# A decoder layer on eight cores: an input projection in two passes, and ada vectors made by TensorE

## The chip, the cores and the metric

The kernel runs as one program on all eight cores of one Trainium2 chip. [...] The transfers of a core run on 16 DMA engines. The metric is the device time of the slowest core, in microseconds (us).

## The reference

One layer of a transformer with 512 tokens and width 1024, all in float32:

```python
ada = silu(c) @ w_ada + b_ada                   # c: one vector; six vectors of 1024
sh1, sc1, g1, sh2, sc2, g2 = split(ada, 6)
h = rmsnorm(x, norm1_g) * (1 + sc1) + sh1
z = h @ w_in + b_in                             # one projection for both head groups
mq, mk, mv, mo, mi, mf, aq, ak, av, iq, ik, iw = split(z)
mq, mk = silu(causal_conv(mq)), silu(causal_conv(mk))        # 4 taps, 4 heads of 128
hm = headnorm(mlstm(mq, mk, mv, mi, mf)) * sigmoid(mo)       # decays from the gates mi, mf
score = sum over 8 index heads of relu(iq @ ik.T) * iw       # causal
ha = headnorm(attention(aq, ak, av) over the 128 best keys of each query)   # 8 heads of 64
x = x + g1 * (concat(hm, ha) @ w_out)
h2 = rmsnorm(x, norm2_g) * (1 + sc2) + sh2
x = x + g2 * peer(h2)    # 8 heads x 16 experts per token, out of 128*128, rows u and v gathered
return rmsnorm(x, final_g)
```

`setup_inputs` draws the weights and scales the five norm vectors by constant factors.

## The kernel before

Each core owns 64 tokens as queries and as output rows, and sees all 512 tokens as keys; it computes keys and values for all of them itself and exchanges nothing with other cores. Width 1024 lies as eight blocks (`kb`) of 128 partitions. The work of each engine is written out by hand, in order, as one program for each engine; semaphores join them. No scheduler moves anything: what stands behind a waiting instruction on its engine waits too. So does what stands behind a waiting load in SyncE's queue.

The stages, in the order of the program:

- *First norm.* SyncE loads `x`, transposed. VectorE makes `sc1` and `sh1` from 512 KB blocks of the ada weights: each `ada_sum` (L814) multiplies a block by `silu(c)`, laid over all partitions, and sums it to one column. 16 of them make `sc1` and `sh1` and eight more `g1`. Then `scaled` is x by the scale, ScalarE makes `hs_hi` (rounded to the fp32r format) and `h_own` (the own tokens), VectorE the remainder `hs_lo` (L869).
- *Projection.* For each of the eight blocks one tile of weights `wa` (1792 columns: 1024 for the attention and index queries, 128 for the index and attention keys `ia`, 512 for the mLSTM keys, 128 `misc`). The queries are two float32 matmuls with `h_own` (L1252, bank 0). The other six tiles of 128 columns are products of three fp32r matmuls each, high by high, high by low and low by high (L1205 to L1207, `three`), so ScalarE makes `wa_hi` (L598) and VectorE `wa_lo` (L873) of each tile. All banks are complete only after block 7.
- *Index and selection.* `qa` is turned back (L887); four index products (L1272), relu, weighted sum, head sum (L1325, the last of them before the value products); then 16 rounds of MAX8 (L927) and replacement (L929) on the `score` row of each query, written as `best_keys`, mark the 128 best keys.
- *Own queries and output gates*: eight steps each (L1279, L1286) on `wqo` tiles; *values*: eight `value_product`s of 12 fp32r matmuls (L1205 to L1207 with `wv_hi` and `wv_lo`; `value_low`, POOL, L498). The convolutions of keys (`conv_keys`, `taps`) and of queries (`conv_queries`, `qtap`) run on GpSimd. Their results are `zk` and `qc` (L679).
- *Attention*: `logits`, `masked` (L971), exponentials, transposes `prob_tr` (L1356), `values`; *mLSTM*: `keys_with_queries` (L1374) times `decay` (L962, L965), then a product with the values.
- *Late ada vectors.* `sc2` and `sh2` come from TensorE: `ada_product` (L1403), 16 blocks of four matmuls of 256 columns in column groups of 32 rows. The late blocks come from SBUF regions `ada_raw`, `ada_side` and `ada_wide`, which other tensors use before.
- *Output projection* (`project`, L1390), second norm, PEER routing, then expert rows by indirect transfers (GpSimd, L559) into a ring of 12 slots of 8 KB per partition (`ring`, `ring_more`); VectorE forms a dot product for each (L1174), TensorE adds the value halves up (L1548).

SyncE's queue fixes the order of all loads: `x`, ada blocks and `wa` tiles by turns, `wqo`, `wv`, `wout`, then late ada blocks. Three waits of it matter here: all `a_done` ahead of the first late ada block, `ada_used` for all 24 sums ahead of late block 0, and `v_done` (all value products) ahead of the blocks in `ada_wide`, behind which come `wq`, the sub-keys, `x_own` and `wg2`.

## Time and profile before

| what | value |
| --- | --- |
| median of three runs | 395.2 us (394.36 to 397.53) |
| the profiled execution | 395.2 us; span 393.4 us (cores 385.2 to 393.4) |
| TensorE busy | 293.8 us, 75% |
| VectorE busy | 237.1 us, 60% |
| ScalarE busy | 147.4 us, 37% |
| GpSimd busy | 109.7 us, 28% |
| transfers | 117.82 MB, mean 300 GB/s; 67.11 MB of it in the software queue (gathers), 50.35 MB in the hardware queue |
| sizes of one load | `x` 512 KB, `wa` 896 KB, ada block 512 KB, `wqo` 512 KB, `wv` 256 KB, `wq` and `wg` 1024 KB |

The span is the profiled time of the slowest core. What it lacks to the execution's time, 1.8 us, lies around the program. The busy times of the engines overlap, so none of them is the time; which of them sets it in each stage has to be read from stretches of the trace. The trace counts a matmul of float32 operands as two records and an fp32r matmul as one: an own-query step of four matmuls stands there as x8.

### The profile page before, as it was taken

What the parts mean: (1) busy time and instruction counts of PE and PEld (TensorE: products, weight loads), DVE (VectorE), ACT (ScalarE), POOL (GpSimd) and SP (SyncE); (2) the same over time, 40 slices, a digit from 0 to 9 for tenths busy, and PEclk for the clock granted to TensorE, in tenths of its full rate; (3) what the DMA queues carried; (4) which work ended last, traced back from release to release, by engine and by line L of the source; (5) the groups of instructions that cost most, each with busy time, mean ns of one, the idle gap of its engine ahead of it and who ended that gap; (6) DMA issues with size and microseconds to landing.
All of it is one profiled execution on the core that took longest, in us unless ns stands there. A gap on an engine that the chain in (4) does not pass through costs nothing.

```text
span 393.4 us, 4533 instructions; the slowest of 8 cores (385.2 to 393.4 us)
## 1 busy us (share of the span) xinstructions
PE 293.8 (75%) x1531; PEld 182.9 (47%) x1531; DVE 237.1 (60%) x554; ACT 147.4 (37%) x370; POOL 109.7 (28%) x109
## 2 busy tenths in 40 slices
PE   5779999899979999998465967529756174666664
PEld 1647666657756667678353523215222042222222
DVE  2679883887998613369279743694346943433342
ACT  1533323456935624022065532333233332223223
POOL 2000000224696000005514554406532064240000
PEclk9997999957978769999588668959965586555555
DMA  7999999999980595997999999999999999999990
GB/s 189 308 346 294 316 336 341 355 305 335 335 289 1 145 374 103 316 333 262 280 343 342 341 343 338 348 345 344 297 336 343 345 341 344 339 337 343 316 305 31
DMA packets 22491, 117.82 MB, mean 300 GB/s; under 512 B 3522, under 2 KB 3522, under 8 KB 12994
## 3 DMA queue, kind: packets, MB, share of 16 engines
q0 software_dynamic: 9504, 67.11, 50.6%
q1 hardware_dynamic: 12818, 50.35, 39.4%
q8 instruction: 12, 0.20, 0.2%
q10 hardware_dynamic: 146, 0.07, 0.1%
q14 instruction: 11, 0.09, 0.1%
HBM read 117.26 MB, written 0.26 MB: 299 GB/s over the span
## 4 chain that ended last, share of the span: by engine, by line
DMA 36%; PE 30%; DVE 15%; ACT 5%; POOL 5%; issue 5%; another core or an unknown queue 3%; POOLq 0%; SPq 0%; DVEq 0%; ACTq 0%
DMA ring<-in_experts,expert 14%; DMA ring<-in_experts,half_row 8%; DMA ring_more<-in_experts,expert 7%; PE bank L1548 4%; DMA ada_early<-in_ada 4%; PE bank L1205 2%; PE bank L1403 2%; POOL taps L506 2%; DMA x<-in_x 2%; PE bank L1206 2%; PE bank L1207 2%; DMA wa_raw<-in_w_a 2%; PE bank L1390 2%; PE bank L1374 2%
## 5 line engine op out<-in xcount | busy, mean ns | idle before, releaser
L1548 PE MATMUL bank<-ring,diag 128*64 128x256 f32 x352 | 67.9, 525 | 46.7 <-ACT diag L788 45.4
L1174 DVE CUSTOM_DVE_ANT_0 dot_junk<-ring,h_tok 128x1024 f32<-128x1024 f32 x44 | 53.1, 1225 | 52.5 <-DMA ring<-in_experts,expert 50.2
L559 POOL DMA_INDIRECT ring<-in_experts,expert x42 | 49.1, 1168 | 102.6 <-PE bank L1548 50.3
L1548 PEld LDWEIGHTS bank<-ring,diag 128*64 128x64 f32 x352 | 35.4, 183 | 82.0 <-issue 78.5
L1548 PE MATMUL bank<-ring_more,diag 128*64 128x256 f32 x160 | 33.1, 548 | 26.3 <-ACT diag L788 26.3
L784 ACT ACTIVATE gelu<-dots 128x1 f32<-128x1 f32 x64 | 12.8, 200 | 87.1 <-DVE dots L1174 87.1
L1174 DVE CUSTOM_DVE_ANT_0 dot_junk<-ring_more,h_tok 128x1024 f32<-128x1024 f32 x20 | 24.2, 1224 | 25.6 <-DMA ring_more<-in_experts,expert 25.4
L1548 PEld LDWEIGHTS bank<-ring_more,diag 128*64 128x64 f32 x160 | 16.2, 190 | 43.7 <-issue 42.7
L498 POOL TENSOR_TENSOR wv_lo<-wv_raw,wv_hi 128x512 fp32r<-128x512 f32 x8 | 13.4, 1688 | 74.0 <-DVE ada_acc L814 72.0
L559 POOL DMA_INDIRECT ring_more<-in_experts,expert x20 | 20.8, 1039 | 39.3 <-PE bank L1548 31.6
L788 ACT ACTIVATE diag<-half_sum,coef 128x64 f32<-128x64 f32 x64 | 22.3, 348 | 11.6 <-PE bank L1548 9.2
L1205 PE MATMUL bank<-hs_hi,wa_hi 128*128 128x512 f32 x48 | 20.9, 436 | 2.9 <-DVE wa_lo L873 2.9
L1206 PE MATMUL bank<-hs_hi,wa_lo 128*128 128x512 f32 x48 | 19.8, 414 | 0.0
L1207 PE MATMUL bank<-hs_lo,wa_hi 128*128 128x512 f32 x48 | 19.7, 411 | 0.0
L785 ACT ACTIVATE coef<-gelu,gate 128x1 f32<-128x1 f32 x64 | 18.8, 294 | 2.1
L506 POOL TENSOR_TENSOR taps<-taps 128x511 f32<-128x511 f32 (+2 forms) x12 | 15.3, 1275 | 13.7 <-ACT taps L629 13.1
L1571 PE MATMUL bank<-wg,silu_rep 128*64 128x512 f32 x32 | 18.3, 669 | 0.0
L814 DVE CUSTOM_DVE_ANT_0 ada_raw<-ada_raw,silu_bc 128x1024 f32<-128x1024 f32 x12 | 17.2, 1454 | 0.4 <-DVE rstd L808 0.2
L1205 PE MATMUL bank<-wv_hi,hs_hi 128*128 128x512 f32 x32 | 15.5, 484 | 2.3 <-POOL wv_lo L498 2.3
L814 DVE CUSTOM_DVE_ANT_0 ada_early<-ada_early,silu_bc 128x1024 f32<-128x1024 f32 x12 | 14.4, 1222 | 1.5 <-DMA ada_early<-in_ada 1.5
L1205 PEld LDWEIGHTS bank<-hs_hi,wa_hi 128*128 128x128 f32 x48 | 9.7, 201 | 11.3 <-issue 6.6
L1206 PE MATMUL bank<-wv_hi,hs_lo 128*128 128x512 f32 x32 | 14.0, 439 | 0.0
(290 smaller groups left out, 523.9 us busy)
## 6 DMA issues: line engine op xcount, KB each, us to landing
ada_raw<-in_ada SPq DMA_DIRECT2D x18, 512.0 KB, 13.5
wa_raw<-in_w_a SPq DMA_DIRECT2D x8, 896.0 KB, 9.7
ada_early<-in_ada SPq DMA_DIRECT2D x12, 512.0 KB, 14.2
wqo_raw<-in_w_qo SPq DMA_DIRECT2D x8, 512.0 KB, 10.9
wout<-in_wout SPq DMA_DIRECT2D x4, 1024.0 KB, 13.0
wq<-in_wq SPq DMA_DIRECT2D x4, 1024.0 KB, 10.2
wg<-in_g SPq DMA_DIRECT2D x4, 1024.0 KB
ada_wide<-in_ada SPq DMA_DIRECT2D x3, 1024.0 KB, 10.4
```

What stands on the lines that cost most here:

```text
L498: pool.tensor_tensor(wv_lo[:, kb % WV_SLOTS, :], wv_raw[:, kb % WV_SLOTS, :], wv_hi[:, kb % WV_SLOTS, :].bitcast(fp32), ALU.subtract).then ...
L506: ins = pool.tensor_tensor(acc, acc, taps[:, c % 2, back, 0:T - back], ALU.add)
L559: pool.indirect_dma_start(out=ring_slot(n), out_offset=None, in_=experts, in_offset=bass.IndirectOffsetOnAxis(ap=expert[:, pair, k:k + 1], ...
L785: own.do(A(coef[:, n:n + 1], gelu[:, n:n + 1], ACT.Copy, scale=gate[:, pair, k:k + 1]))
L788: A(diag[:, n % 2, :], half_sum[:, 0:OWN], ACT.Copy, scale=coef[:, n:n + 1]).then_inc(S("diag"), 1)
L814: V.tensor_tensor_reduce(out=chunk, in0=chunk, in1=silu_bc[:, :], scale=1.0, scalar=0.0, op0=ALU.mult, op1=ALU.add, accum_out=ada_acc[:, n ...
L1174: V.tensor_tensor_reduce(out=dot_junk[:, n % 2, :], in0=ring_slot(n)[:, 0:D], in1=h2_tok[:, :], scale=1.0, scalar=0.0, op0=ALU.mult, op1=A ...
L1205: mm(dst, a_hi, b_hi, start=start, stop=False, skip_group_check=True)
L1206: mm(dst, a_lo, b_hi, start=False, stop=False, skip_group_check=True)
L1207: return mm(dst, a_hi, b_lo, start=False, stop=stop, skip_group_check=True)
L1548: ins = mm(y_bank[k][below(half), 0:D // 4], diag[:, n % 2, :], v[:, c], start=(n == 0), stop=(n == SLOTS - 1))
L1571: ins = mm(end_bank[0][below(k), :], silu_rep[:, kb, :], wg2[:, kb, c], start=(kb == 0), stop=False)
```

## The change

The first pass of the projection keeps only the queries and `ia` (1152 columns, `wa`); mLSTM keys, `misc` and attention keys become a second pass, `key_pass`, over tiles `wk` of 640 columns, with its own high and low parts. The gate columns move into `ia`. Index products, head sum and selection begin behind the first pass; `key_pass` 2 to 7 stands among and behind the index products. The `sc1` and `sh1` vectors are no longer VectorE's: `ada_vector` makes a row of each on TensorE (eight float32 matmuls of 256 columns in column groups), ScalarE copies it (`vector_line`), and `vector_columns` turns it into two columns with two one-column matmuls. Ada weights are loaded as 1 MB pairs of blocks. VectorE keeps the eight `g1` sums, later in its program. `conv_queries` and the convolution of the last key tile move from GpSimd to VectorE, and `keys_low` of four tiles to GpSimd. The logits use one bank, and the late ada products stand together.

```diff
+            def ada_vector(n):
+                pe.wait_ge(S(f"ada_in{n % ADA_SLOTS}"), 16 * (n // ADA_SLOTS + 1))
...
+                if n >= 2:
+                    pe.wait_ge(S("ada_line"), n - 1)
+                    pe.wait_ge(S("h_scaled"), n - 1)
+                chunk = ada_slot(n).rearrange("p (k c) -> p k c", k=KB)
+                for r in range(2):
+                    for g in range(4):
+                        kb = 4 * r + g
+                        ins = mm(vector_row(n)[32 * g:32 * g + 32, :], silu_c[:, kb:kb + 1].broadcast_to([P, 32]),
+                                 chunk[:, kb, :], start=(r == 0), stop=(r == 1), skip_group_check=True)
+                ins.then_inc(S("ada_mv"), 1)
+            def vector_columns(n):
+                pe.wait_ge(S("ada_line"), n + 1)
...
+                for a in range(2):
+                    ins = mm(vector_col(n, a), ada_line[:, n % 2, a * P:(a + 1) * P], pick1[:, 0:1], start=True, stop=True,
+                             skip_group_check=True)
+                ins.then_inc(S("ada_col"), 1)
...
-                for n, (b, c) in enumerate([(bank[1], IA), (bank[6], MISC)] + [(k_bank[c], MK + c * P) for c in range(M_HEADS)]):
-                    ins = three(b[:, :], hi(c), lo(c), hs_hi[:, kb, :], hs_lo[:, kb, :], first, last)
...
+                three(bank[1][:, :], ia_hi[:, kb % 2, :], ia_lo[:, kb % 2, :], hs_hi[:, kb, :], hs_lo[:, kb, :], first, last
+                      ).then_inc(S("p1_done"), 1)
+            def key_pass(k, begin=0, end=5):
+                pe.wait_ge(S("wk_low"), k + 1)
+                tiles = [(bank[6], K_MISC)] + [(k_bank[c], c * P) for c in range(M_HEADS)]
+                for b, c in tiles[begin:end]:
+                    ins = three(b[:, :], wk_hi[:, k % 2, c:c + P], wk_lo[:, k % 2, c:c + P], hs_hi[:, k, :], hs_lo[:, k, :],
+                                k == 0, k == KB - 1)
...
+            for kb in range(KB):
+                if kb + AHEAD < KB:
+                    ada_vector(kb + AHEAD)
+                first_pass(kb)
+                if kb + AHEAD < KB:
+                    vector_columns(kb + AHEAD)
+                if kb >= 5:
...
+                    if kb < 7:
+                        key_pass(kb - 5)
...
+            key_pass(2, 2, 5)
             pe.wait_ge(S("qa_ready"), 1)
-            pe.wait_ge(S("a_out"), 2)
-            for p in range(PAIRS):
-                index_product(p)
...
+            index_product(0)
+            index_product(1)
+            key_pass(3, 0, 2)
+            index_product(2)
+            index_product(3)
+            key_pass(3, 2, 5)
+            key_pass(4, 0, 1)
             pe.wait_ge(S("idx_added"), PAIRS)
-            mm(bank[0][:, :], half_sum[:, :], score[:, :], start=True, stop=True).then_inc(S("idx_sum"), 1)
+            mm(bank[0][:, :], half_sum[:, :], score[:, :], start=True, stop=True).then_inc(S("idx_dot"), 1)
+            key_pass(4, 1, 5)
+            key_pass(5)
+            key_pass(6)
+            key_pass(7)
...
+            value_product(4)
             turn_gates()
+            value_product(5)
+            logits(1)
             value_product(6)
-            logits(0)
-            gate_columns()
-            value_product(7)
-            logits(1)
             logits(2)
             keys_with_queries()
+            value_product(7)
+            logits(3)
```

Three places show how the rows of the engines move.

On TensorE, at the first block of the projection, before (`bank0` holds the queries, `bank1` the index keys, the other banks what is now the second pass):

```order
L1252 MATMUL bank0<-wa_raw_50,h_own_104 64x512 [waits h_own,wa_in0]
L1252 MATMUL bank0<-wa_raw_50,h_own_104 64x512
L1205 MATMUL bank1<-hs_hi_63,wa_hi_51 128x512 [waits wa_low,h_low]
L1206 MATMUL bank1<-hs_hi_63,wa_lo_52 128x512
L1207 MATMUL bank1<-hs_lo_64,wa_hi_51 128x512
L1205 MATMUL bank6<-hs_hi_63,wa_hi_51 128x512
...
L1205 MATMUL bank4<-hs_hi_63,wa_hi_51 128x512
L1206 MATMUL bank4<-hs_hi_63,wa_lo_52 128x512
L1207 MATMUL bank4<-hs_lo_64,wa_hi_51 128x512
```

The same place after the change (L1319 is `ada_vector`, L1329 `vector_columns`; `pick` is a column that adds the four column groups):

```order
L1319 MATMUL bank<-ada_early,silu_c 32x256 [waits h_scaled,ada_line,ada_in3]
L1319 MATMUL bank<-ada_early,silu_c 32x256 x7
L1361 MATMUL bank<-wa_raw,h_own 64x512 [waits h_own,wa_in0]
L1361 MATMUL bank<-wa_raw,h_own 64x512
L1290 MATMUL bank<-hs_hi,ia_hi 128x512 [waits wa_low,h_low]
L1291 MATMUL bank<-hs_hi,ia_lo 128x512
L1292 MATMUL bank<-hs_lo,ia_hi 128x512
L1329 MATMUL bank<-pick_142,ada_line 128x1 [waits ada_line]
L1329 MATMUL bank<-pick_142,ada_line 128x1
```

Of 18 fp32r matmuls three are left in a block, and an ada product with its own load and two semaphores stands ahead of it.

On VectorE, behind the last round of the selection, before (`zq` are the own queries ahead of the convolution):

```order
L957 TENSOR_SCALAR score<-score 128x512
L962 TENSOR_TENSOR decay<-wcol,bank 128x1024 [waits k_ready,wcol]
L965 TENSOR_SCALAR decay<-decay 128x1024 [waits dve_own]
L966 TENSOR_TENSOR score<-score,causal 128x512
L971 ISA prob,s_max<-bank,score 128x512 [waits logits,dve_own]
L971 ISA s_max 128x1
L973 TENSOR_SCALAR s_neg<-s_max 128x1 [waits dve_own]
```

The same place after the change (L1029 is `masked`, L866 `ada_sum` of `g1`; the first `masked` and two sums stand just ahead):

```order
L1029 ISA prob_a,s_max<-bank,score 128x512 [waits logits]
L1029 ISA s_max 128x1
L1031 TENSOR_SCALAR s_neg<-s_max 128x1 [waits dve_own]
L1039 TENSOR_TENSOR zq<-bank,cols 128x272 [waits qo_done]
L1042 TENSOR_TENSOR zq<-zq,valid_105 128x4x4 [waits dve_own]
L1046 TENSOR_TENSOR qtap<-zq,cols 128x256 [waits dve_own]
L1046 TENSOR_TENSOR qtap<-zq,cols 128x256 x3
L1050 TENSOR_TENSOR qtap<-qtap 128x256 [waits dve_own] x3
L1057 TENSOR_TENSOR decay<-wcol,bank 128x1024 [waits k_ready,wcol]
L1060 TENSOR_SCALAR decay<-decay 128x1024 [waits dve_own]
L1029 ISA prob_b,s_max<-bank,score 128x512 [waits logits]
...
L866 ISA ada_raw,ada_acc<-ada_raw,silu_bc 128x1024 [waits ada_in1]
```

The second `masked`, and with it the second logits, now stands ahead of the query path and of `decay`; the last two `g1` sums stand behind the third.

In SyncE's queue, around the late ada blocks, before:

```order
L358 DMA ada_raw<-in_ada 128x1024 [waits ada_used]
L380 DMA wv_raw<-in_w_v 128x512 [waits wv_low]
L388 DMA wout<-in_wout 128x2048
L374 DMA wqo_raw<-in_w_qo 128x1024 [waits qo_done]
L358 DMA ada_side<-in_ada 128x1024
L380 DMA wv_raw<-in_w_v 128x512 [waits wv_low]
L374 DMA wqo_raw<-in_w_qo 128x1024 [waits qo_done]
L358 DMA ada_raw<-in_ada 128x1024
L380 DMA wv_raw<-in_w_v 128x512 [waits wv_low]
L358 DMA ada_raw<-in_ada 128x1024 x2
L363 DMA ada_wide<-in_ada 128x2x1024 [waits v_done]
```

The same place after the change:

```order
L402 DMA wv_raw<-in_w_v 128x512 [waits wv_low] x2
L410 DMA wout<-in_wout 128x2048
L374 DMA ada_side<-in_ada 128x2048
L410 DMA wout<-in_wout 128x2048
L374 DMA ada_raw<-in_ada 128x2048 [waits ada_used]
L374 DMA ada_raw<-in_ada 128x2048
L374 DMA ada_wide<-in_ada 128x2048 [waits v_done]
L468 DMA wq<-in_wq 128x2048
```

The wait for all `g1` sums has moved from the middle of the `wqo` and `wv` loads to their end; the four blocks behind it are now two pairs.

## Rows read from the trace of the kernel before

**Rows 1.** Stretches: us; busy us of PE, PEld, DVE, ACT, POOL; PEclk; DMA share; GB/s.

```profile
79.00:93.00 14.00, 14.00 (x41) 8.04 (x41) 10.65 (x21) 7.51 (x13) 5.82 (x5) 0.51 0.99 315
117.00:133.00 16.00, 14.92 (x63) 9.78 (x62) 13.94 (x31) 10.08 (x18) 7.58 (x10) 0.90 0.03 7
133.00:144.00 11.00, 11.00 (x69) 8.41 (x68) 2.23 (x5) 3.13 (x9) 0.42 (x1) 0.53 1.00 341
152.00:158.00 6.00, 6.00 (x89) 4.18 (x87) 0.89 (x2) 0.62 (x2) 0.00 (x0) 1.00 0.20 44
158.00:200.00 42.00, 33.95 (x289) 27.11 (x292) 22.48 (x90) 8.34 (x26) 10.76 (x12) 0.88 0.93 302
200.00:380.00 180.00, 108.81 (x552) 54.28 (x552) 101.21 (x253) 62.83 (x204) 63.07 (x55) 0.69 0.99 337
```

**Rows 2.** The chain that ended last: start, us, what.

```profile
29.39 0.43 PE bank L1206
...
352.76 30.91 DMA ring<-in_experts,half_row
```

**Rows 3.** Timeline of TensorE up to the end of the projection.

```profile
12.04 1.87 PE L1218 MATMUL bank<-ones,x_sq 128*128 128x1 f32 x8 [2.73 <-DVE x_sq L841]
...
25.42 1.08 PE L1252 MATMUL bank<-wa_raw,h_own 128*64 128x512 f32 x4 [0.56 <-ACT h_own L606]
...
74.20 1.00 PE L1279 MATMUL bank<-h_own,wqo_raw 128*128 128x68 f32 x8
```

**Rows 4.** Timeline of TensorE behind it, to the output projection.

```profile
76.43 4.95 PE L1272 MATMUL bank<-ia,qa 64*128 64x512 f32 x8 [0.64 <-DVE qa L887]
...
89.36 1.42 PE L1205 MATMUL bank<-wv_hi,hs_hi 128*128 128x512 f32 x1
...
105.70 1.00 PE L1279 MATMUL bank<-h_own,wqo_raw 128*128 128x68 f32 x8
106.64 0.65 PE L1286 MATMUL bank<-wqo_raw,h_own 128*64 128x256 f32 x4
107.22 0.50 PE L1205 MATMUL bank<-wv_hi,hs_hi 128*128 128x512 f32 x1
...
110.10 1.00 PE L1279 MATMUL bank<-h_own,wqo_raw 128*128 128x68 f32 x8
...
133.09 6.57 PE L1374 MATMUL bank<-qc,zk 128*128 128x64 f32 x32
...
152.08 1.93 PE L1403 MATMUL bank<-ada_side,silu_c 128*32 128x256 f32 x32
...
159.85 1.95 PE L1390 MATMUL bank<-wout,cat 128*64 128x256 f32 x16
```

**Rows 5.** Timeline of ScalarE: two tiles of `wa`, and the own queries.

```profile
42.06 0.85 ACT L598 ACTIVATE wa_hi<-wa_raw 128x768 fp32r<-128x768 f32 x1 [1.46 <-DMA wa_raw<-in_w_a]
...
60.73 0.84 ACT L598 ACTIVATE wa_hi<-wa_raw 128x768 fp32r<-128x768 f32 x1 [2.92 <-DMA wa_raw<-in_w_a]
...
126.82 0.42 ACT L679 ACTIVATE qc<-qtap 128x256 f32<-128x256 f32 x1 [1.60 <-POOL qtap L520]
```

**Rows 6.** Timeline of VectorE: ada sums, a row operation, selection rounds.

```profile
74.54 1.23 DVE L814 CUSTOM_DVE_ANT_0 ada_early<-ada_early,silu_bc 128x1024 f32<-128x1024 f32 x1
78.14 2.28 DVE L814 CUSTOM_DVE_ANT_0 ada_raw<-ada_raw,silu_bc 128x1024 f32<-128x1024 f32 x1
...
104.11 1.49 DVE L937 SCALAR_TENSOR_TENSOR rows<-rows 4x512 f32<-4x512 f32 x1 [0.30 <-DVE score L929]
...
114.25 0.69 DVE L927 MAX8 best<-score 128x8 f32<-128x512 f32 x1 [0.22 <-DVE rows L946]
...
115.77 0.69 DVE L927 MAX8 best<-score 128x8 f32<-128x512 f32 x1
```

**Rows 7.** Timeline of GpSimd: the first value remainders and the first gather.

```profile
75.86 5.68 POOL L498 TENSOR_TENSOR wv_lo<-wv_raw,wv_hi 128x512 fp32r<-128x512 f32 x3 [72.00 <-DVE ada_acc L814]
...
178.57 1.12 POOL L559 DMA_INDIRECT ring<-in_experts,expert  x1 [44.75 <-DVE expert L1150]
```

More of the change, by code:

```diff
@@ L399, in _ @@
             wa_load(2)
[L400 to L406 removed]
+            ada_load(6)
+            wa_load(3)
+            ada_load(7)
+            wa_load(4)
+            wa_load(5)
+            wk_load(0)
+            wa_load(6)
+            wk_load(1)
+            wa_load(7)
+            wk_load(2)
+            wk_load(3)
@@ new lines, in _ @@
+            idx_relu(0)
+            idx_relu(1)
+            keys_high(4)
+            idx_relu(2)
+            idx_relu(3)
+            keys_high(5)
+            act.wait_ge(S("ada_used"), 2)
+            own.did(A(rows[:, ROW_W, :], ia[MI:MI + 4, :], ACT.Copy))
+            own.do(A(rows[:, ROW_L, :], ia[MF:MF + 4, :], ACT.Copy))
+            own.did(A(rows[:, ROW_MX, :], rows[:, ROW_L, :], ACT.Abs))
+            keys_high(6)
+            own.settle()
+            own.do(A(rows[:, ROW_MX, :], rows[:, ROW_MX, :], ACT.Exp, scale=-1.0))
@@ L854, in _, with scale_tokens @@
             dve.sem_inc(S("rstd"), 1)
-            ada_sum(1)
-            own.settle()
-            shift_and_scale(0)
-            own.settle()
-            dve.wait_ge(S("rstd_bc"), 1)
-            for kb in range(KB):
+            def scale_tokens(kb):
+                shift_and_scale(kb)
+                own.settle()
                 if kb >= 2:
@@ L881, in _ @@
                                            ALU.mult))
-            for n in range(ADA_G1, ADA_G1 + 4):
-                ada_sum(n)
             dve.wait_ge(S("tok_tr"), 1)
@@ L947, in _, with conv_keys, masked @@
             dve.sem_inc(S("rows_ready"), 1)
-            best_keys(1)
+            dve.wait_ge(S("zk_ready"), M_HEADS)
+            edge = lambda a: a.rearrange("p (n t) -> p n t", t=OWN)[:, 0:T // OWN - 1, OWN - CONV_W:]
+            for c in range(M_HEADS):
+                ins = V.tensor_tensor(edge(zk[:, c, :]), edge(zk[:, c, :]), edge(valid[:, :]), ALU.mult)
+                own.did(ins)
+            own.settle()
+            dve.sem_inc(S("zk_masked"), 1)
+            def conv_keys(c):
+                w = lambda back: cols[:, C_CONVK + 4 * (CONV_W - 1 - back) + c:C_CONVK + 4 * (CONV_W - 1 - back) + c + 1]
+                own.do(V.tensor_scalar(conv[:, :], zk[:, c, :], w(0), None, ALU.mult))
+                for back in range(1, CONV_W):
+                    ins = V.scalar_tensor_tensor(out=conv[:, back:], in0=zk[:, c, 0:T - back], scalar=w(back),
+                                                 in1=conv[:, back:], op0=ALU.mult, op1=ALU.add)
+                    if back < CONV_W - 1:
+                        own.do(ins)
+                ins.then_inc(S("conv_dve"), 1)
+            conv_keys(3)
+            best_keys(1)
+            best_keys(1)
+            own.do(V.tensor_scalar(score[:, :], score[:, :], (NEG + TAKEN) / 2, NEG, ALU.is_gt, ALU.mult))
+            own.do(V.tensor_tensor(score[:, :], score[:, :], causal[:, :], ALU.add))
+            def masked(p):
+                dve.wait_ge(S("logits"), p + 1)
+                own.do(V.tensor_tensor_reduce(out=prob(p), in0=logit_bank[:, :], in1=score[:, :], scale=1.0,
+                                              scalar=-3.0e38, op0=ALU.add, op1=ALU.max, accum_out=s_max[:, p:p + 1]))
+                V.tensor_scalar(s_neg[:, p:p + 1], s_max[:, p:p + 1], -A_DH ** -0.5, None, ALU.mult
+                                ).then_inc(S("s_masked"), 1)
+            masked(0)
+            ada_sum(0)
+            ada_sum(1)
+            masked(1)
             dve.wait_ge(S("qo_done"), KB)
@@ L1406, in ada_product @@
                     ins.then_inc(S("ada_mm"), 1)
+            own_queries(0)
+            own_queries(1)
+            pe.wait_ge(S("a_out"), 2)
+            for j in range(NT):
+                ins = tr(bank[6][:, j * A_DH:(j + 1) * A_DH], zmisc[0:A_DH, j * P:(j + 1) * P], ident[0:A_DH, 0:A_DH])
+            ins.then_inc(S("misc_tr"), 1)
+            own_queries(2)
+            logits(0)
+            pe.wait_ge(S("zk_ready"), 1)
+            for kb in range(3):
+                own_gates(kb)
+            pe.wait_ge(S("misc"), 1)
@@ L1581, in _ @@
             ins.then_inc(S("sq_sum"), 1)
-_INS = ["x", "cols", "rows", "ada", "w_a", "w_qo", "w_v", "g2", "wout", "wq", "keys", "experts"]
+_INS = ["x", "cols", "rows", "ada", "w_a", "w_k", "w_qo", "w_v", "g2", "wout", "wq", "keys", "experts"]
 def lay_out(inputs):
```

629 lines of the change are left out of this document (332 added, 297 removed).

## The prediction, made before the changed kernel ran

> **What bounds the kernel now.** I began at the end, with the chain of waits. Its last long link is a gather of half an expert row that lands at 383.7 us [rows 2], and from 200 us on the transfer engines are 0.99 busy at 337 GB/s [rows 1]: the last half of the kernel is a stream of expert rows that no compute engine holds up. So the change, all of it ahead of the gathers, can only move when that stream becomes continuous. I therefore read the transfers by stretches backwards. They are 0.93 busy from 158 to 200 us, 0.20 from 152 to 158, full from 133 to 144, and 0.03 from 117 to 133 [rows 1]. The two holes are places where SyncE sat behind a semaphore that TensorE had not yet raised. After 158 us there is no hole worth the name. What is left to move then is three wq tiles (3.15 MB), wg2 (4.19 MB) and 67.11 MB of gathers, 74.5 MB in 225.7 us, 0.330 MB/us. So in the kernel before, the end is the time at which the stream closes up, 158, plus bytes by that rate.
>
> Next I read TensorE, since it opens those holes. It works almost without a gap from 25.4 us, when the first block of the projection begins, to 74.2, when the projection ends [rows 3]; then index products (76.4), value products, key by query products (133.1) and the output projection (159.9) [rows 4]. It is busy throughout, but the granted clock was 0.51 from 79 to 93 us and 0.53 from 133 to 144 [rows 1], that is, the 1.2 GHz level: in both places sparse work stands ahead of the drop (index products that wait for ScalarE; logits that wait for VectorE). A 512-column fp32r matmul takes 0.43 us at that level [rows 2] and 0.24 at 2.4 GHz (12 of them in a value product from 107.22 to 110.10) [rows 4].
>
> **The sum, part by part.** Times are for the profiled execution: 393.4 us of span, 395.2 us in all, which is also the median of the runs shown.
>
> *Ada vectors.* Removed: 16 VectorE sums of 1.23 us [rows 6], some 20 us of VectorE, which ran beside TensorE. Added: eight products in column groups. A late product of eight matmuls of this shape takes 0.96 us (16 in 1.93) [rows 4]; a pair of one-column matmuls 0.93 us (four in 1.87) [rows 3]. Together 15 us of TensorE. Three of the eight stand ahead of the first block, in a row of products and ScalarE copies; I estimate that block at 29 us instead of 25.4.
>
> *First pass.* A block is 1.08 us for qa [rows 3] and three matmuls of 0.24, 1.8 us, or 3.7 with an ada product and a pair. Transfers are slower than that. ScalarE's wait for a wa tile ended at 42.06 us for tile 3 and at 60.73 for tile 6 [rows 5], and between them lie three wa tiles and six ada blocks, 5.90 MB: 0.316 MB/us. At 42.06 us 11.54 MB had come (x 2.10, eleven ada blocks 5.77, four wa tiles 3.67). In the new order tile 4 of wa ends 13.4 MB, so 48 us; a step of 1.05 + 0.59 MB takes 5.2 us against 3.7 of TensorE. The pass is paced by transfers up to block 4, and part of the ada products costs nothing there. Then: block 4 to 49.8, its column pair 50.7, block 5 52.5, second-pass tile 0 (15 matmuls, 3.6 us) from about 53 to 56.6, block 6, tile 1, block 7: the first pass ends at 63.8.
>
> *Second pass.* Six more tiles 21.6 us, transposes 0.6, four index products 4.95 as before [rows 4], the head sum 1.1: 92.0 us. Before, the same point (projection, index products and head sum done) was 89.4, when the first value product begins [rows 4], counting three own-query and own-gate steps that are now still to come (4.6 us). So TensorE gains about 2 us here, not the 15 us by which the index part now ends earlier.
>
> *Value stage.* Ahead of the second logits stand eight own-query steps of 0.94, eight own-gate steps of 0.58, six value products of 2.88 [rows 4], two logits of 1.1, gate columns and transposes 2, and a new wait of about 1: turn_gates now needs ScalarE's mo_tok, which is queued behind value_high(7), which waits for value product 4, the one just ahead of the transposes. Sum 34.6, so 126.6 us.
>
> *Selection.* One round is 1.52 us (114.25 to 115.77) [rows 6], 16 rounds 24 us. They start at about 78 instead of behind the head sum at 89.4, and are no longer what VectorE is late for: first mask by about 116. But VectorE's queue now holds masked(1), which waits for the second logits, ahead of zq, of seven query-convolution operations that GpSimd did, of decay, of masked(2) and of the ada sums 2 and 3. Pricing VectorE by width (0.69 us for 512 columns, 1.23 for 1024) [rows 6], masked(1) ends at 127.5, the convolution at 131.1, and qc, which ScalarE finished at 127.2 before [rows 5], at 131.5. Nothing hides that: the key by query product waits for it with the seventh value product, the masks and SyncE behind.
>
> *The stream.* Decay, masked(2) and the two sums end at 136.4. This is the new gate: SyncE waits for all eight ada sums before the ada pairs 0 and 1, and everything else is queued behind. From there 82.4 MB go out (ada pairs 7.34, wq 4.19, keys and x_own 0.65, wg2 4.19, gathers 67.11; before, the part after the value products began at about 133). The two ends of the rate are 0.330, as after 158, and 0.337, as after 200 [rows 1]. With 2 us to the first landing, my allowance, the stream ends between 382.6 and 387.7, against 383.7. The output projection can't begin before the last ada pair has come, 24 us after the gate, or 161 against 159.9 [rows 4]; first gather 18.7 us later as before (178.6) [rows 7], while the queue is still full. Both ways agree on +1 us. I add 0.5 for the sparse 6 us after the second pass (own queries, logits, gates), where the clock may fall as it did at 79: **397 us, no change that a measurement of this kernel can tell** (it can't tell within 1%, 4 us).
>
> *A price from both sides.* POOL's subtractions and VectorE share time: an ada sum takes 1.23 us alone and 2.28 [rows 6] while value_low runs on POOL [rows 7], and the six row operations took 9.9 us (104.11 to 114.0) under POOL's work. By the short end (0.7 each) the new row stage takes 4.7, by the long end 9.9. I take the short end, since POOL waits for taps then. The Trainium skill, "GPSIMD Engine Reference", section Key points, says that GpSimd shares its SBUF interfaces with VectorE and contends with instructions that have two SBUF inputs. The trace agrees for the sums (2.28 against 1.23); MAX8 stays at 0.69 [rows 6]. By that rule the new subtractions for keys on POOL would stretch the sums and the row stage wherever they overlap, and the sum would be 401, the second rival.
>
> **Rivals.** *Faster, 390.* All small terms fall on the good side: the rate after the gate is 0.337 (-1.2 against the end before), no turn_gates wait (-1), index products at the 2.4 GHz level, so 1.1 each (-0.6), convolution operations that overlap their predecessors (-1), no clock loss. Gate at 133, stream end near 379. For it: the key matmuls now stand densely round the index products. Against: it needs all of them.
>
> *Slower, 401: VectorE and POOL.* If the row stage takes 9.9 us and the convolution of the fourth key tile doubles, zk_masked and the taps come 5 us later, and POOL's second and third convolutions end at about 121, past value product 4. Then value_high(7), mo_tok and the transposes follow, TensorE stands for about 4 us, and the gate moves to 140. It decides from about 3 us of delay on, below which TensorE still has other work.
>
> *Slower, 404: the clock in the first pass.* With gaps of about a microsecond in each block, TensorE may sit at 1.2 GHz. There a block with its ada product and pair costs about 6.7 us (2.2 + 3 times 0.43 + 1.9, and 0.9 to 1.9 for the pair), more than the 5.2 of transfers, for five blocks: +7.5 us on everything behind. Against: at that price it would be busy all the time, and the dense stretch from 117 to 133 was granted 0.90 [rows 1].
>
> **How the numbers follow.** No change (393 to 400) 0.47, all on the good side 0.2, VectorE and POOL 0.17, clock 0.13, something larger 0.03. The range 388 to 405 takes in the good end and the slow clock. Faster by over 1% (below 391.2): 0.22; within: 0.43; slower (above 399.2): 0.35.
>
> **What would show it.** Right: the first pass ends between 62 and 66 us with TensorE waiting for wa and ada tiles; selection starts before 80; qc comes at 130 to 133; the ada pairs 0 and 1 are issued at 135 to 138 and the transfers are full from there. Wrong: qc well before 127, with the transfers full before 130 (faster); TensorE waiting for turn_gates or value_high for 3 us and more, or granted 0.5 for most of 30 to 50 us (slower). The whole argument fails if the gathers stop being back to back.

## The result: slower by 1.3%

The changed kernel took 400.3 us (median of 4 runs, 398.3 to 402.3) against 396.4 us for the kernel before beside it, a ratio of 1.013 (95% interval 1.009 to 1.018). A second measurement, on the chip of a later group of runs, gave 1.0145 (1.006 to 1.023). So it is slower by about 1.3%: not the likeliest case of the prediction, no change at 397 us, but inside its range of 388 to 405, and the case to which it gave 0.35.

The profiled execution took 398.3 us, with a span of 396.6 us on the slowest core.

### The profile page after: what moved, and what is told of

The parts are those of the page before. It is cut to its first block, busy times and chain, and to the rows that moved or that the text cites. A ratio compares the mean times of both kernels' runs of the same rounds, so it can differ in the third digit from the quotient of the medians.

```text
span 396.6 us, 4854 instructions; the slowest of 8 cores (388.4 to 396.6 us)
## 1 busy us (share of the span) xinstructions
PE 289.9 (73%) x1686; PEld 176.7 (45%) x1686; DVE 217.5 (55%) x538; ACT 147.2 (37%) x381; POOL 105.4 (27%) x103
## 3 DMA queue, kind: packets, MB, share of 16 engines
q0 software_dynamic: 9504, 67.11, 50.0%
## 4 chain that ended last, share of the span: by engine, by line
DMA 44%; PE 36%; DVE 10%; ACT 4%; issue 3%; POOL 1%; SPq 0%; ACTq 0%; DVEq 0%; POOLq 0%
DMA ring<-in_experts,expert 25%; DMA ring_more<-in_experts,expert 8%; PE bank L1290 5%; PE bank L1696 5%; PE bank L1291 5%; PE bank L1292 4%; DMA ada_raw<-in_ada 4%; DMA wa_raw<-in_w_a 3%; DMA wk_raw<-in_w_k 3%; PE bank L1519 2%; DMA cols<-in_cols 2%; PE bank L1407 2%; POOL ring L576 1%; PE bank L1414 1%; PE bank L1473 1%
## 5 line engine op out<-in xcount | busy, mean ns | idle before, releaser
L1696 PE MATMUL bank<-ring,diag 128*64 128x256 f32 x352 | 65.3, 510 | 51.8 <-ACT diag L840 51.8
L1696 PEld LDWEIGHTS bank<-ring,diag 128*64 128x64 f32 x352 | 33.9, 179 | 87.2 <-issue 84.4
L1696 PE MATMUL bank<-ring_more,diag 128*64 128x256 f32 x160 | 34.6, 563 | 28.2 <-ACT diag L840 28.2
L576 POOL DMA_INDIRECT ring_more<-in_experts,expert x20 | 21.8, 1088 | 36.3 <-PE bank L1696 34.6
L539 POOL TENSOR_TENSOR wk_lo<-wk_raw,wk_hi 128x640 fp32r<-128x640 f32 x2 | 4.2, 2088 | 67.9 <-ACT wk_hi L632 67.9
L1290 PE MATMUL bank<-hs_hi,wk_hi 128*128 128x512 f32 x40 | 16.4, 411 | 0.6 <-DVE wk_lo L918 0.6
L1292 PE MATMUL bank<-hs_lo,wk_hi 128*128 128x512 f32 x40 | 15.7, 392 | 0.0
L1291 PE MATMUL bank<-hs_hi,wk_lo 128*128 128x512 f32 x40 | 15.6, 390 | 0.0
L530 POOL TENSOR_TENSOR taps<-taps 128x511 f32<-128x511 f32 (+2 forms) x9 | 10.5, 1165 | 11.1 <-ACT taps L667 10.6
L1292 PE MATMUL bank<-wv_lo,hs_hi 128*128 128x512 f32 x32 | 13.1, 409 | 0.0
L522 POOL TENSOR_TENSOR wv_lo<-wv_raw,wv_hi 128x512 fp32r<-128x512 f32 x8 | 10.7, 1340 | 5.6 <-ACT wv_hi L651 5.6
L979 DVE MAX8 best<-score 128x8 f32<-128x512 f32 x16 | 11.1, 694 | 1.0 <-DVE score L981 0.4
```

The costliest lines, as they stand in the source:

```text
L522: pool.tensor_tensor(wv_lo[:, kb % WV_SLOTS, :], wv_raw[:, kb % WV_SLOTS, :], wv_hi[:, kb % WV_SLOTS, :].bitcast(fp32), ALU.subtract).then ...
L576: pool.indirect_dma_start(out=ring_slot(n), out_offset=None, in_=experts, in_offset=bass.IndirectOffsetOnAxis(ap=expert[:, pair, k:k + 1], ...
L979: V.max(best8[:, :], score[:, :]).then_inc(rnd, 1)
L1290: mm(dst, a_hi, b_hi, start=start, stop=False, skip_group_check=True)
L1291: mm(dst, a_lo, b_hi, start=False, stop=False, skip_group_check=True)
L1292: return mm(dst, a_hi, b_lo, start=False, stop=stop, skip_group_check=True)
```

## The profile after

In the rows PE is TensorE (PEld its weight loads), DVE VectorE, ACT ScalarE, POOL GpSimd and SPq SyncE's queue of loads; a `bank` is a PSUM bank, which matmuls write. First the stretches of the slowest core, as in [rows 1], with 152 to 164 us cut finer:

```profile
79.00:93.00 14.00, 14.00 (x74) 11.37 (x72) 12.91 (x25) 9.99 (x15) 6.96 (x5) 1.00 0.89 319
117.00:133.00 16.00, 14.12 (x68) 9.98 (x67) 8.86 (x22) 7.53 (x15) 1.47 (x2) 1.00 0.36 129
133.00:144.00 11.00, 10.51 (x70) 8.39 (x70) 5.12 (x13) 8.51 (x21) 0.86 (x1) 1.00 0.59 188
152.00:158.00 6.00, 2.10 (x33) 0.79 (x32) 1.44 (x4) 0.00 (x0) 0.00 (x0) 0.95 1.02 348
158.00:164.00 6.00, 3.48 (x32) 1.19 (x32) 0.00 (x0) 0.00 (x0) 0.00 (x0) 0.50 1.01 261
200.00:380.00 180.00, 103.14 (x512) 49.89 (x512) 97.77 (x245) 61.08 (x195) 63.24 (x56) 0.69 1.00 337
```

Up to 144 us TensorE is better off than before: it has the full clock in the two stretches that were granted 0.51 and 0.53 [rows 1]. From 152 to 164 the roles are exchanged. Before, TensorE was busy for all of 152 to 158 with transfers at 0.20 [rows 1]; now the transfers are full and TensorE is busy for 5.6 us of 12. From 200 us on the transfers run as before, at 337 GB/s in both.

The timeline of TensorE shows what it waits for (start us, us, engine, line, what; in brackets idle time before and what ended it):

```profile
66.60 1.98 PE L1400 MATMUL bank<-ia,qa 64*128 64x512 f32 x4
...
88.70 1.90 PE L1407 MATMUL bank<-h_own,wqo_raw 128*128 128x68 f32 x16
...
121.17 0.44 PE L1422 MATMUL bank<-ident,mo_tok 128*128 128x128 f32 x2 [1.05 <-ACT mo_tok L739]
...
130.34 3.76 PE L1503 MATMUL bank<-qc,zk 128*128 128x64 f32 x32 [0.83 <-issue]
...
155.58 1.07 PE L1534 MATMUL bank<-ada_wide,silu_c 128*32 128x256 f32 x16 [2.56 <-DMA ada_wide<-in_ada]
158.30 1.93 PE L1534 MATMUL bank<-ada_wide,silu_c 128*32 128x256 f32 x16 [1.65 <-DMA ada_wide<-in_ada]
162.46 1.94 PE L1534 MATMUL bank<-ada_raw,silu_c 128*32 128x256 f32 x16 [2.22 <-DMA ada_raw<-in_ada]
164.32 3.56 PE L1519 MATMUL bank<-wout,cat 128*64 128x256 f32 x16
```

Before, TensorE waited for none of these loads; the last ada product there, right ahead of the projection, has no wait in brackets:

```profile
158.87 1.05 PE L1403 MATMUL bank<-ada_raw,silu_c 128*32 128x256 f32 x16
```

The key by query product starts at 130.3 us, earlier than before (133.1) [rows 4]. The output projection behind the last ada pair starts at 164.3, later than before (159.9) [rows 4]. So 7 us are lost between the two, 6.4 of them in three waits for ada pairs.

Why these pairs are late stands in SyncE's queue, and VectorE's and ScalarE's timelines show what it waited for:

```profile
134.96 0.80 SPq L374 DMA_DIRECT2D ada_raw<-in_ada  x2
136.97 0.33 SPq L374 DMA_DIRECT2D ada_wide<-in_ada  x1
137.34 0.84 SPq L468 DMA_DIRECT2D wq<-in_wq  x1
138.22 0.99 SPq L374 DMA_DIRECT2D ada_wide<-in_ada  x2
147.18 0.33 SPq L374 DMA_DIRECT2D ada_raw<-in_ada  x1
147.55 1.37 SPq L474 DMA_DIRECT2D keys<-in_keys  x2
```

```profile
76.84 0.70 DVE L979 MAX8 best<-score 128x8 f32<-128x512 f32 x1 [0.21 <-DVE score L970]
...
91.89 0.68 DVE L989 SCALAR_TENSOR_TENSOR rows<-rows 4x512 f32<-4x512 f32 x1 [0.29 <-DVE score L981]
...
96.35 0.21 DVE L998 TENSOR_TENSOR rows<-rows 4x64 f32<-4x64 f32 x1
...
125.50 0.69 DVE L1029 CUSTOM_DVE_ANT_0 prob_a<-bank,score 128x512 f32<-128x512 f32 x1 [6.86 <-PE bank L1473]
...
133.50 1.42 DVE L866 CUSTOM_DVE_ANT_0 ada_raw<-ada_raw,silu_bc 128x1024 f32<-128x1024 f32 x1
```

```profile
129.82 0.42 ACT L748 ACTIVATE qc<-qtap 128x256 f32<-128x256 f32 x1 [5.05 <-DVE qtap L1050]
```

VectorE's last `g1` sum ends at 134.9, and the same moment SyncE issues ada pairs 0 and 1; the last value product ends 2 us later and releases the wide pairs. The last pair (147.18) has a gate of its own: it comes into the place of pair 0, so TensorE must have used that one first. No run moved this gate by itself. It opens 8 us later than before (146.0 against 137.9 us on the middle core, with two single blocks there), where the first late ada products stood ahead of the last logits. VectorE had stood for 6.9 us ahead of the second `masked`, with two of those sums queued behind it.

The end of the chain, as in [rows 2], and the first gather, as in [rows 7]:

```profile
147.18 15.23 DMA ada_raw<-in_ada
162.46 1.94 PE bank L1534 x16
164.39 3.50 PE bank L1519 x16
...
184.67 1.11 POOL ring L576
...
351.40 32.15 DMA ring<-in_experts,expert
```

The last ada pair is now in the chain that ended last, and the first gather comes at 184.7 us instead of 178.6 [rows 7].

## The experiments

Three theories. **A**: the loss is made by the loads behind two gates, all `g1` sums and all value products; the last ada pair, behind them in the queue, then sets the projection and the first gather. **B**: the loss is TensorE's extra work, 15 us of ada products in the first pass. **C**: the loss is TensorE at 1.2 GHz in the projection.

All kernels in one table. Times are of the profiled executions, the median of the eight cores: issue of ada pair 0 (in the kernel before, of its first half), issue of the first wide pair, TensorE's waits for ada loads ahead of the projection (summed on each core), start of the projection, first gather, and time from the first gather to the start of VectorE's last operation. The ratio is to the kernel before, with its interval.

| kernel | pair 0 | wide | waits | projection | gather | gather to end | ratio |
| --- | --- | --- | --- | --- | --- | --- | --- |
| before | 88.4 | 126.8 | 0 | 155.9 | 174.6 | 210.9 | 1 |
| changed | 132.3 | 135.8 | 5.7 | 161.8 | 182.0 | 208.6 | 1.013 (1.009 to 1.018) |
| changed, again | 133.9 | 136.1 | 5.8 | 163.3 | 183.5 | 208.7 | 1.0145 (1.006 to 1.023) |
| sums early | 122.2 | 135.5 | 1.9 | 157.1 | 176.4 | 207.4 | 1.0045 (1.001 to 1.008) |
| values first | 132.7 | 133.5 | 6.2 | 161.6 | 181.6 | 207.0 | 1.019 (1.013 to 1.025) |
| two moves | 121.5 | 130.1 | 0 | 153.1 | 171.8 | 209.6 | 0.993 (0.990 to 0.996) |
| three moves | 120.9 | 129.0 | 0.2 | 152.2 | 170.9 | 208.7 | 0.989 (0.983 to 0.995) |
| last wait filled | 121.4 | 129.3 | 0 | 150.6 | 170.3 | 208.5 | 0.989 (0.983 to 0.994) |
| projection early | 122.0 | 130.1 | 0 | 148.6 | 176.8 | 209.7 | 0.997 (0.994 to 1.001) |
| clock filler | 134.5 | 136.7 | 2.0 | 162.8 | 181.6 | 208.4 | 1.018 (1.007 to 1.029) |
| ada twice | 134.6 | 138.4 | 5.4 | 164.1 | 184.0 | 210.0 | 1.022 (1.013 to 1.031) |
| ada left out | 135.0 | 137.0 | 5.2 | 163.1 | 182.6 | 208.3 | 1.017 (1.012 to 1.022) |
| before, values late | 88.5 | 143.7 | 0 | 168.7 | 187.4 | 208.9 | 1.029 (1.022 to 1.036) |

In "last wait filled" and "projection early" the projection begins ahead of the last pair, so its start can't be compared with the others. In "clock filler" part of the wait is filled with matmuls.

The column before the ratio is the finding: from the first gather to the end it is 207 to 211 us in every kernel, while the first gather moves over 17 us. 67.11 MB at 337 GB/s take 199 us; the rest is the start of the stream, when the transfer engines aren't full, and what follows the last landing.

**Sums early.** Two sums into VectorE's wait:

```diff
             masked(0)
             ada_sum(0)
             ada_sum(1)
+            ada_sum(2)
+            ada_sum(3)
             masked(1)
...
             masked(2)
-            ada_sum(2)
-            ada_sum(3)
```

> The changed kernel with one edit: the g1 sums 2 and 3 stand ahead of the second masked on VectorE, in the 6.9 us in which it waits for the second logits, and no longer behind the third masked. Theory A (the loss is made by the loads behind the two gates, all g1 sums and all value products, which set the last late ada pair, with it the output projection and the first gather): ada pairs 0 and 1 are issued at 119 to 123 us instead of 131 to 135, ahead of the value products' gate, so that 5.2 MB instead of 7.3 are left behind that gate; the last pair lands 3 to 5 us earlier, the first gather (177 to 185 before this edit) 2 to 4 us earlier, and the time is 396 to 398 us against 400. Theory B (the loss is TensorE's own extra work in the first pass, 15 us of ada products): TensorE is as late as ever, the time stays within 1 us of 400. Theory C (the loss is TensorE at 1.2 GHz in the projection, 3.5 us instead of 1.95): the gaps in which TensorE waits for ada pairs get shorter, so up to 1.5 us faster, not more.

Measured 395.5 us, 1.0045: most of the loss is gone, by moving two VectorE instructions of 1.2 us. Pair 0 goes out 10 us earlier, the gather comes 5.6 us earlier, more than A's 2 to 4. By the ratios the time fell by some 3.5 us, within A's 2 to 4 and beyond C's 1.5; B forecast nothing. (The 395.5 us can't be set beside 400, since the kernel before took 393.9 beside it.) TensorE came to its first late ada product at the same time (144.5 against 144.9 us), and the last pair was issued at the same time (145.7 against 146.0). But where TensorE waited for it, it landed 8 to 11 us after its issue instead of 11 to 17, with less queued ahead of it.

**Values first**, the order before of two TensorE steps:

```diff
-            keys_with_queries()
             value_product(7)
+            keys_with_queries()
             logits(3)
```

> The changed kernel with one edit: the eighth value product stands ahead of the key by query product instead of behind it. Theory A: all value products are done about 4 us earlier (132 instead of 136 us), so the last ada pairs are issued right behind pairs 0 and 1; on cores where the g1 sums were the earlier gate by 5 us that is worth 4 us, on the others 2; the first gather 1.5 to 3 us earlier, 397 to 399 us against 400. Theory B: no change, since TensorE does the same work in another order. Theory C: at most 1 us.

Measured 1.019, gather 181.6: no gain, and A's forecast of 1.5 to 3 us was wrong. The wide pairs moved from 135.8 to 133.5 only, because the sums' gate (132.7) stands ahead of them in the queue. A had priced this as if the gates were added; the later one counts. TensorE came to its first late ada product 2 us earlier (142.8 us) and waited: the projection started at 161.6, as in the changed kernel.

**Two moves**, the two edits above together:

> The changed kernel with two of the three moves: g1 sums 2 and 3 ahead of the second masked, and the eighth value product ahead of the key by query product; the second logits stay where the change put them. Theory A, with the two gates as alternatives of which the later counts: the first edit alone took the sums' gate away and left all value products (135.5 us) as the gate, the second alone did nothing because the sums' gate stood at 133; together the wide pairs go out at 131 to 133, and the first gather comes at 172 to 174 us, 1 to 3 us behind the three moves' 170.9; time 0.990 to 0.997 of the kernel before. If the second logits were what counts, it is 176, as with the sums alone.

Measured 0.993, gather 171.8, as A forecast. What was worth nothing alone is worth 4.6 us of gather once the other gate is open. The projection starts 4.0 us earlier than with the sums alone; in 1.9 of them TensorE comes earlier to its late ada products, the rest are its waits for them.

**Three moves** adds `logits(1)` right behind `value_product(4)`:

> The changed kernel with three edits: g1 sums 2 and 3 ahead of the second masked, the eighth value product ahead of the key by query product, and the second logits right behind value product 4, where TensorE waited 1 us for the gates' copy. Theory A: pairs 0 and 1 go out at about 121 us, all value products are done at 131, the last pair lands at 149 to 153 instead of 157 to 162, TensorE and no longer a transfer is then late for the projection, which starts 4 to 6 us earlier; 394 to 396 us against 400, no slower than the kernel before. Theory B: within 1.5 us of 400. Theory C: 398.5 at best.

Measured 388.4 us, 0.989: faster than the kernel before. The gather comes 11 us earlier than in the changed kernel, the time is 2.4% below it (0.989 over 1.013). A forecast 394 to 396, 4 to 6 us under the changed kernel; it gave back more. The projection starts 9.6 us earlier, 5.5 of them TensorE's waits and 3.3 its earlier arrival at the late ada products, and the low clock in the projection is gone: 18.7 us from its start to the gather on each core, against up to 20.7. TensorE and SyncE on its slowest core:

```profile
149.63 2.80 PE L1534 MATMUL bank<-ada_wide,silu_c 128*32 128x256 f32 x48
154.16 1.07 PE L1534 MATMUL bank<-ada_raw,silu_c 128*32 128x256 f32 x16 [1.74 <-DMA ada_raw<-in_ada]
155.16 1.95 PE L1519 MATMUL bank<-wout,cat 128*64 128x256 f32 x16
```

```profile
120.62 0.80 SPq L374 DMA_DIRECT2D ada_raw<-in_ada  x2
131.12 0.33 SPq L374 DMA_DIRECT2D ada_wide<-in_ada  x1
```

One wait of 1.7 us is left where there were three of 6.4 together, and the first eight matmuls of the projection (16 records, the "16 matmuls" of the forecasts) take 1.95 us instead of 3.56.

**Last wait filled** puts the first eight of those matmuls ahead of the last pair and ScalarE's root ahead of its copy:

```diff
-            ada_product(8, BLOCKS)
+            ada_product(8, BLOCKS - 2)
...
             project(0, 4, 0)
+            ada_product(BLOCKS - 2, BLOCKS)
```

> The three-move kernel with two more edits: the first 16 matmuls of the output projection stand ahead of the last two ada blocks, so that TensorE does them while it waits for that pair (0 to 1.7 us on the cores), and ScalarE's root for the attention heads stands ahead of its copy of the ada rows. Unlike the kernel that put the whole projection ahead, the ada rows are copied and turned beside the projection as before. Theory A: the first gather 0 to 1.7 us earlier than the three moves' 170.9 us, and since from the first gather to the end it is 207 to 211 us in every kernel so far, the time 0.984 to 0.990 of the kernel before. If the copy of the ada rows comes late for the projection's second half, it is no faster than the three moves.

0.989, gather 170.3: not told apart from the three moves. There was little to fill: on five of the eight cores of the three moves that wait was 0.25 us or less.

**Projection early** puts all of the projection among the ada products:

```diff
-            ada_product(8, BLOCKS)
...
             project(0, 4, 0)
+            ada_product(8, 10)
...
             project(0, 4, 1).then_inc(S("proj_done"), 1)
+            ada_product(10, 12)
             pe.wait_ge(S("cat"), 2)
             for k in range(2):
                 project(4, KB, k).then_inc(S("proj_done"), 1)
+            ada_product(12, BLOCKS)
...
-            pe.wait_ge(S("cat"), 2)
-            for k in range(2):
-                project(4, KB, k).then_inc(S("proj_done"), 1)
```

> The kernel with the three moves (g1 sums early, eighth value product first, second logits early), and in addition the output projection put among the late ada products, which it doesn't need: ScalarE's root for the attention heads ahead of its copy of the ada rows, VectorE's x2 ahead of the ada columns. Theory A: in the three-move kernel TensorE waited 0.3 to 1.7 us for the last pair, and ScalarE's root 4.8 us behind it; now only the ada columns are left behind the last pair, so the first gather comes 1 to 2 us earlier (170.9 us on the middle core there), 386 to 388 us against 388.4 on the same kind of comparison (ratio to before 0.983 to 0.988). If the ada rows' copy and turn, now behind the projection, cost more than the wait did, it is 1 us slower than the three moves.

A miss: 0.997, gather 176.8 instead of 170.9. Core 0 of this kernel:

```profile
155.80 3.67 PE L1521 MATMUL bank<-wout,cat 128*64 128x256 f32 x32
159.40 1.07 PE L1536 MATMUL bank<-ada_wide,silu_c 128*32 128x256 f32 x16
160.29 1.05 PE L1536 MATMUL bank<-ada_raw,silu_c 128*32 128x256 f32 x16
162.05 0.66 PE L1618 MATMUL bank<-ident,ada_row 128*128 128x128 f32 x4 [0.72 <-ACT ada_row L779]
...
165.70 1.08 PE L1640 MATMUL bank<-x_amp,wq 128*128 128x65 f32 x8 [0.92 <-DVE x_amp L1153]
...
167.90 5.33 PE L1640 MATMUL bank<-x_amp,wq 128*128 128x65 f32 x24
```

TensorE no longer waits for a pair, but now the last ada products end at 161.3, and behind them stands a chain of short steps (copy, turn, scale, queries) with gaps, granted 0.50, the 1.2 GHz level, at its end (167.9 to 173.3): 24 records take 5.33 us, where the changed kernel's take 2.84. So I read it that the projection had been the cover for the copy of the ada rows; no run separates this from the clock.

**Clock filler**, idle matmuls in the three waits:

```diff
+                    if m in (10, 12, 14):
+                        for _ in range({10: 2, 12: 1, 14: 2}[m]):
+                            mm(bank[3][:, :], ones[:, :], causal[:, :], start=True, stop=True)
```

> The changed kernel with five idle matmuls of 512 float32 columns on TensorE in the places where it waits for the last three ada pairs; they write a bank that nobody reads any more. Theory A (the last ada pair sets the projection's start): the projection starts where it did (161.8 us on the middle core), only its first 16 matmuls take 1.95 us on every core instead of 2 to 3.7, so the first gather is 0 to 1.7 us earlier and the time 0 to 1.5 us less than the changed kernel's. Theory C (the 1.2 GHz level in that stretch is the loss): the whole 4 to 5 us come back.

```profile
163.01 1.07 PE L1537 MATMUL bank<-ada_raw,silu_c 128*32 128x256 f32 x16 [1.01 <-DMA ada_raw<-in_ada]
164.01 1.95 PE L1519 MATMUL bank<-wout,cat 128*64 128x256 f32 x16
```

The clock came back on all cores (18.7 us from projection to gather on each, against up to 20.4), the time did not: 399.4 us beside 399.3 for the changed kernel. C falls as the main cause; the 1.9 us by which the gather comes earlier than in the changed kernel beside it can't be seen at this interval.

**Ada twice** and **ada left out**, the suspected cost of B doubled and taken away:

```diff
-                for r in range(2):
+                for r in [0, 1] * (1 if n < AHEAD else 2):
```

> The changed kernel with the ada products of blocks 3 to 7 computed twice, the second time over the first, which doubles a suspected cost: 40 more matmuls of 256 columns, 5.3 us of TensorE at 1.07 us for eight. Theory A (the first pass is paced by its tiles, and the loss lies behind the selection): the 3 us in which TensorE waited for tiles from 37 to 47 us take up part of it, TensorE ends the second pass 2 to 3 us later, and the time is 1.5 to 3 us over the changed kernel's. Theory B (TensorE's total sets the end): 5 us over it. If it is under 1 us, the ada products cost nothing at all.

```diff
-                for r in range(2):
-                    for g in range(4):
+                late = n >= AHEAD
+                for r in range(1 if late else 2):
+                    for g in range(1 if late else 4):
...
-                                 chunk[:, kb, :], start=(r == 0), stop=(r == 1), skip_group_check=True)
+                                 chunk[:, kb, :], start=(r == 0), stop=(late or r == 1), skip_group_check=True)
```

> The changed kernel with one matmul instead of eight in the ada products of blocks 3 to 7: this leaves out most of the scale and shift of five blocks, and takes away 35 matmuls of 256 columns, 4.7 us of TensorE, with all loads, copies and waits in place. Theory A (the first pass is paced by the transfers): TensorE only waits longer for its tiles, the selection and the gates come 0 to 2 us earlier, and the time is 0 to 2 us under the changed kernel's (ratio to before 1.009 to 1.014). Theory B: 4 to 5 us come back, and the changed kernel without these products is as fast as the kernel before.

Measured 1.022 and 1.017 against 1.0145: five more products cost 3 us by the medians, with intervals that overlap; five fewer give nothing, where B forecast 4 to 5 us and A 0 to 2. B falls for these 4.7 us of the 15; the three products ahead of the first block no run takes away. Waits of TensorE from 28 to 58 us, changed kernel and ada left out, on core 3 of both (who waited for what: us, times, longest):

```profile
PE bank L1361 <- DMA wa_raw<-in_w_a: 2.2, 3, 1.2
PE bank L1319 <- DMA ada_early<-in_ada: 0.9, 1, 0.9
```

```profile
PE bank L1362 <- DMA wa_raw<-in_w_a: 3.3, 3, 1.6
PE bank L1320 <- DMA ada_early<-in_ada: 1.7, 2, 1.0
PE bank L1320 <- DMA ada_raw<-in_ada: 1.2, 1, 1.2
```

Without the products TensorE only waits more for its tiles (6.2 us instead of 3.1).

**Before, values late** is the mirror: the change's order of value product and key by query product, in the kernel before:

```diff
-            value_product(7)
             logits(1)
             logits(2)
             keys_with_queries()
+            value_product(7)
```

> The kernel before with one edit, the order that the change made: the eighth value product behind the logits and the key by query product instead of ahead of them. Theory A: all value products are done 4 to 7 us later (127 us on the middle core before), the pairs behind that gate land as much later, the projection starts 3 to 5 us later; 398 to 400 us against 395.5. Theory B: no difference over 1 us, the same matmuls in another order. Theory C: a difference only by the clock in the projection, at most 1.5 us.

Measured 404.8 us, 1.029: slower, as A said, but not by A's mechanism, and with 11 us against the kernel before beside it instead of 2.5 to 4.5. The wide pairs went out 17 us later, not 4 to 7, and still TensorE waited for no ada pair on any core (waits 0 in the table): the projection was late because TensorE itself was. So this run says nothing for or against A's loads.

```profile
130.42 3.78 PE L1349 MATMUL bank<-ia,qa 64*128 64x512 f32 x4 [3.23 <-DVE decay L965]
134.13 7.09 PE L1374 MATMUL bank<-qc,zk 128*128 128x64 f32 x32
...
149.68 1.09 PE L1356 MATMUL bank<-ident,prob 128*128 128x128 f32 x4 [4.37 <-DVE sdec L982]
...
169.08 1.05 PE L1403 MATMUL bank<-ada_raw,silu_c 128*32 128x256 f32 x16
```

The eighth value product had filled TensorE's wait for the second logits. Without it TensorE stood for 3.2 us, and the stretch from 130 to 144 us was granted 0.51, so the key by query product took 7.09 us, the value product behind it was slow as well, and a second wait of 4.4 us followed. I had priced only the swapped work.

## Why the forecast missed its likeliest case

By the steps of the prediction:

- *Ada vectors and first pass*: right. The first pass ended near 62.5 us (63.8 forecast), the selection began at 76.8 (78). For 4.7 of the 15 us of TensorE, ada left out showed that transfers covered them.
- *Second pass*: 88.7 us instead of 92.0. The first pass had ended 1.3 us earlier, and index products among key products ran at the full clock: 1.98 us for two (the row at 66.60), where four took 4.95 [rows 4].
- *Value stage and selection*: `masked(1)` at 125.5 (126.6 forecast for its logits), `qc` finished at 130.2 (131.5), the wait for the gates' copy 1.05 us (about 1). The row stage took 4.7 us, the short end that I chose. From 88.7 to the end of the second logits it was 36.8 us where the sum had 34.6; that this and the second pass nearly cancel is luck.
- *The gate*: 135.0 us (136.4). Right, with its cause: the sums behind `masked(2)`.
- *The stream*: this step failed. It said that the projection starts at 161, 24 us behind the gate, and the first gather 18.7 us later "while the queue is still full", so that only bytes count. Measured: the last pair landed 27.4 us behind the gate, at 162.4. It is issued only at 147.2, when TensorE has used two other blocks, and shares the transfer engines with the sub-keys. Then came 1.9 us of its product, left out of my sum, and 20.4 us to the gather instead of 18.7. So the gather was 6.1 us later than before. Nor is the queue full at that point, in either kernel: as the gathers begin, the transfer engines are busy 59% of 180 to 185 us before (the first row) and 41% of 185 to 190 us after (the second). The last gather's bytes came at 388.2 us on the slowest core, against 384.6 before: 3.6 us later, where the sum had 1.

```profile
180.00:185.00 5.00, 4.63 (x46) 4.27 (x45) 4.51 (x25) 1.35 (x4) 2.35 (x3) 1.00 0.59 213
```

```profile
185.00:190.00 5.00, 4.63 (x46) 4.27 (x45) 4.43 (x25) 1.36 (x4) 2.38 (x3) 1.00 0.41 85
```

The time follows the first gather, not the gate plus bytes: with 182.0 against 174.6 us on the middle core, and 2.3 us less from gather to end (why it is less, no run shows), the difference is some 5 us; the measurement says 5.3 (1.3% of 395). A second choice hid part of it: I compared with the slowest core of before, whose projection began at 159.9, where the middle one began at 155.9.

- *Rivals*: VectorE and POOL (401) did not come: TensorE stood 1 us and not 4. The clock in the first pass (404) did not come: 28 to 38 us was granted 0.84 and the next 20 us 1.00. The time came near the first of these by luck: what happened, TensorE waiting for transfers ahead of the projection, stood in the sum with 1 us and in no rival. The faster case (390) was there to be had, by two sums, one value product and one `logits` in other places (three moves, 0.989, some 391 us).
- *What would show it*: the signs of being right, up to the issue of pairs 0 and 1 at 135, came within 0.1 us of their ranges or inside them, and the kernel was still slower. Only the transfers were full from 140 and not from 135. None of the signs looked at the way from that issue to the first gather.
- *Arithmetic*: the bytes listed behind the gate add up to 83.5 MB, not 82.4; one wq tile is counted twice, in the 7.34 and in the 4.19. With 82.4 the ends of the stream come out at 382.9 and 388.1. The remark that TensorE gains about 2 us in the second pass has the wrong sign: the three steps (4.6 us) were done by 89.4 before and still to come at 92.0, so it lost 7 by these figures (measured 4); the sum doesn't use it. The faster rival's terms add up to 391.4, not 390.

## What to carry to other kernels

A stream that looks like the bound has a starting point; ask which instruction issues its first transfer, and follow the path to that, since the time behind it was 207 to 211 us in each version here. When a load waits behind several semaphores, the latest one counts, so one fix can be worth nothing alone and several microseconds beside the other. And before an instruction is put into a queue, look whether someone else's load waits for it: two sums of 1.2 us, behind a wait on VectorE, held back 7.3 MB of loads, the last of which TensorE needed for the projection.

## What the runs showed of the hardware

Where matmuls were taken out of a stage that waits for transfers, the granted clock of TensorE was lower. From 38 to 48 us the mean over the eight cores is 0.83 with 35 matmuls less in the first pass (ada left out), 0.99 or more in both profiles of the changed kernel, and 1.00 with the products doubled. The slowest core of ada left out was then granted 0.55 from 48 to 58 us, where the slowest of the changed kernel had 1.00: TensorE was busy throughout with fewer matmuls, so part of the work removed was given back. Three of its cores did so in that stretch (0.55, 0.60, 0.70); but in the second profile of the changed kernel three had 0.66 to 0.83 too. The first row is of ada left out, the second of the changed kernel:

```profile
48.00:58.00 10.00, 10.00 (x28) 5.86 (x25) 6.35 (x15) 4.81 (x11) 0.00 (x0) 0.55 0.54 192
```

```profile
48.00:58.00 10.00, 9.44 (x42) 6.04 (x41) 6.79 (x13) 5.15 (x12) 0.00 (x0) 1.00 0.57 192
```

The Trainium skill, "TensorE: Matmul & The Clock Gate", section "HAM oscillation — how this bites in real kernels", describes matmuls that fall to the lower clock because each burst waits for a transfer. The traces agree: 158 to 164 us of the changed kernel, with 3.5 us of work in 6 us, was granted 0.50.
